# A four-layer decoder in fp32 halves: order of level products, weight splits and copies of k in its two recurrent layers

## The chip, the cores and the metric

The kernel runs on one core of one Trainium2 chip. The metric is the device time of one execution in microseconds (us). Three executions of the kernel before were timed; another was profiled. TensorE's granted clock was at full speed (1.00 of 2.4 GHz) over the whole profiled span.

## The reference

256 tokens of 1024 features go through four layers. Each layer is a mixer and an MLP with squared ReLU, each behind an RMS norm and each added back to x; a last norm ends it.

```python
for i in range(DEPTH):                      # DEPTH = 4
    mixer, j = i % 3, i // 3
    h = rmsnorm(x, norm_mix[i])
    if mixer == 0:   y = hgrn2_mixer(h, a_w_in[j], lower_bounds[j], ...)   # layers 0 and 3
    elif mixer == 1: y = moba_mixer(h, ...)                                # layer 1
    else:            y = pool_mixer(h, ...)                                # layer 2
    x = x + y
    x = x + sqrelu_mlp(rmsnorm(x, norm_mlp[i]), mlp_w1[i], mlp_w2[i])
return rmsnorm(x, norm_final)
```

The change touches only the recurrent mixer, `hgrn2_mixer`. It projects h to q, f, v and a gate g (4 x 1024 columns). Then, with 8 heads of 128 features:

```python
q = silu(q)
log_f = logaddexp(log(lb), log1p(-lb) + log_sigmoid(f))    # lb is 0 in layer 0
k = (1 - lb) * sigmoid(-f)
# linear attention with decay: o[t] = sum over s <= t of (q[t] . k[s] exp(cumsum(log_f)[t] - cumsum(log_f)[s])) v[s]
o = rmsnorm(o, head_norm)
return (o * silu(g)) @ w_out
```

## The kernel before

**Numbers in halves.** Every weight arrives in fp32. ScalarE copies it to a rounded high part (`whi`, L1049) and VectorE subtracts that to get a low part (`wlo`, L1428); together this is a "split". Each product of x and a weight is three products on TensorE (high with high, low with high, high with low). Weights come in groups of 512 columns, a group in two units of 128 x 2048 elements (1 MB), into two buffers that alternate by group. SyncE loads a unit into `raw` when VectorE has split the unit of the same place two groups earlier. ScalarE may split a unit when the group that used its buffer has been used (`used`).

**Signals.** Each engine runs its own list of instructions, in order, and waits on semaphores. The order of the work on every engine is written out by hand; there is no planner. A wait holds up all that stands behind it on its engine.

**The recurrent mixer, in the order of TensorE.** Eight weight groups, `g0` to `g0+7`: f in two groups, q in two, v in two, the gate in two. f and v are computed with tokens on partitions ("W", 512-column products, L551 to L553), q and the gate with features on partitions ("T", 256-column products, L536 to L539). One call of `group` fills two PSUM banks; after each half bank (a "quarter") it calls a function that may put other work between.

- f (`g0`, `g0+1`) into acc[0] to acc[3].
- First q group (`g0+2`) into the two hb banks. Then `k_transposes` 0 and 1 (L773) from k to the two misc banks. In layer 0 two decay products (`e_step`, L790 and L791) follow.
- Second q group (`g0+3`), again into the hb banks: it needs the first q bank emptied by VectorE (`silu_z(4)`, L1566, the number is that of the bank in order), and from its 13th product on the second unit of the weights. Two decay products after its second quarter. Then (layer 3) two more, k transposes 2 and 3, decay products 4 and 5.
- v (`g0+4`, `g0+5`) and gate (`g0+6`, `g0+7`), 16 quarters of 12 or 24 products. The first v group takes both banks' first halves (weight unit 0) in quarters 0 and 1, then their second halves. Between the quarters stand the levels.

**The levels.** The attention with decay is cut into 2 sets of 4 heads ("quads") x 8 levels. Level n takes operands that VectorE multiplies from exponentials and q or k (`operands`, L1677 and L1679 for q and k), TensorE makes four 128x128 products (`level_product`, L802, into acc[2] or acc[3]), VectorE selects from the result by a mask (`select`, L1690 or L1692). The exponentials are those of decay sums: TensorE makes them by a product with 0/1 matrices (`e_step`, into acc[0] or acc[1]), ScalarE takes Exp (`ex_step`, L1200). With level n TensorE also makes decay products 6+2n and 7+2n; decay product i waits for the exponential of i-2, since they share a bank. `operands` of an even level wait for exponentials up to 2n+3, all operands from level 2 on for the product two levels earlier. Which level stands after which quarter is one list for TensorE, ScalarE and VectorE alike:

```python
after_quarter = [(0,), (1,), (2, 3), (4,), (5,), (6, 7), (8,), (9,), (10, 11), (12,), (13,), (14, 15), (), (), (), ()]   # L376
for level in after_quarter[quarters[0]]:
    level_step(level)                   # TensorE: L802, then two of L790/L791
```

After quarter 1 TensorE also makes the products of quad 0's diagonals (L813). VectorE computes `operands(0)` and `operands(1)` ahead of the quarters, then (layer 3) the low part of `g0+4`'s second unit, and after each level `operands` of the level two further on.

**The gates on ScalarE and VectorE.** From each bank of f: `gate_a` (ScalarE: copy L1128, Abs L1098, Exp L1100, Ln L1102; VectorE: L1536, and in layer 3 L1542, L1544, L1545, L1547, of which L1545 is the `turn` that releases ScalarE), `gate_b` (layer 3 only: Abs, Exp, Ln again, and L1554), `gate_c` (ScalarE L1140 and L1141, VectorE L1560). c is the half of the columns, t the token tile. In the second half (c = 1) splits and the emptying of q banks stand between:

```python
for c in range(2):                       # VectorE, L1612
    gate_a(c, 0)
    if c:
        split_unit(g0 + 3, 0)
        silu_z(4, q_bank(4))
    split_unit(g0 + 2 + c, 1)
    gate_a(c, 1)
    if c:
        silu_z(5, q_bank(5))
    gate_b(c, 0); gate_b(c, 1); gate_c(c, 0); gate_c(c, 1)
```

ScalarE has the same, with the split of `g0+4`'s first unit behind `gate_a(1, 1)` in layer 3. Then follow on ScalarE exponentials 0 and 1, two silus (`silu_a`: Abs, Exp, Ln; VectorE L1576; `silu_b`: Exp L1154; VectorE L1583), copies 0 and 1 of the transposed k (`kT_copy`, L1167), exponentials 2 and 3. The k transposes 2 and 3 on TensorE wait for copies 0 and 1, as they use the same banks.

Of the kernel before, what the change touches and what calls it, by code (L numbers as in the profile page):

```python
# [120 lines left out]
def build_decoder(nc, x, norm_mix, norm_mlp, norm_final, a_w_in, a_lower_bound, a_head_norm, a_w_out,  # L121
# [40 lines left out]
    with ctx:  # L162
# [165 lines left out]
        def free_count(layer):  # L328

            return {0: 0, 1: 12, 3: 24}[layer]  # L330
# [42 lines left out]

        after_quarter = [(0,), (1,), (2, 3), (4,), (5,), (6, 7), (8,), (9,), (10, 11), (12,), (13,), (14, 15), (), (), (), ()]  # L376


        def wait_level_taken(eng, j, level):
# [655 lines left out]
        def _(act):  # L1035
# [4 lines left out]
            def split_unit(g, u, it=None, n=2048, free=None):  # L1040

                loads = 16 * (g // 2 + 1)
                act.wait_ge(raw_in[g % 2][u], loads if it is None else 32 * it + loads)
                if free is not None:
                    act.wait_ge(unit_free, free)
                elif g >= 2:
                    signal, at, step = used(g - 2)
                    act.wait_ge(signal, at if it is None else step * it + at)
                act.activation(whi[:, g % 2, u, 0:n], raw[:, g % 2, u, 0:n], ACT.Copy).then_inc(hi_done, 1)  # L1049
# [54 lines left out]
            for layer in range(DEPTH):  # L1104
                n = mix_norm(layer)
                g0, b0 = first_group[f"in{layer}"], first_bank[f"in{layer}"]
# [16 lines left out]
                if layer % 3 == 0:  # L1123
                    def gate_a(c, t):
                        z = v[:, t, c * CH:(c + 1) * CH]
                        act.wait_ge(col_ready, n // 2 + 1)
                        act.wait_ge(bank_ready, b0 + 2 * c + t + 1)
                        ch.did(act.activation(z, acc[2 * c + t][:, :], ACT.Copy, scale=rcol[:, t:t + 1]))  # L1128
                        ch.settle()
                        ln_1p_exp(z, scratch[t][0])  # L1130
# [12 lines left out]
                    def silu_a(k, s, z):  # L1143

                        act.wait_ge(bank_free, free_count(layer) + k - 3)
                        done = k - 6
                        if 8 * j + done > 0:
                            act.wait_ge(silu_done, 8 * j + done)
                        t = scratch[s][0].rearrange("p (t x) -> p t x", t=TT)
                        ln_1p_exp(z, t)  # L1150
# [14 lines left out]
                    def kT_copy(k):  # L1165
                        act.wait_ge(kT_mm, 4 * j + k + 1)
                        act.activation(kq[:, k // 2, :, 2 * (k % 2):2 * (k % 2) + 2, :].rearrange("p t h x -> p h t x"),  # L1167
                                       misc[k % 2][:, :].rearrange("p (h t x) -> p h t x", h=2, t=TT), ACT.Copy)\
                            .then_inc(kT_sb, 1)

                    for c in range(2):
                        gate_a(c, 0)
                        if c:
                            split_unit(g0 + 3, 0)
                        split_unit(g0 + 2 + c, 1)
                        gate_a(c, 1)
                        if c and layer == 3:
                            split_unit(g0 + 4, 0)
                        gate_b(c, 0)
                        gate_b(c, 1)  # L1180
                        gate_c(c, 0)
                        gate_c(c, 1)
                    def q_bank(k):
                        h = 2 * (k % 2)
                        return qq[:, (k - 4) // 2, :, h:h + 2, :].rearrange("p t h x -> p t (h x)")
# [6 lines left out]
                    def ex_step(i):  # L1192
                        u, tile, pair = i // 4, i // 2 % 2, i % 2
                        act.wait_ge(e_mm, 32 * j + i + 1)
                        if u == 1:
                            act.wait_ge(silu_done, 8 * j + 2)
                        if u >= 2:
                            act.wait_ge(p_done, 16 * j + 2 * (u - 1))
                        to = E[u % 2].rearrange("p (l t h x) -> p h l t x", l=2, t=TT, h=4)
                        act.activation(to[:, 2 * pair:2 * pair + 2, :, tile, :],  # L1200
                                       acc[i % 2][:, :].rearrange("p (h l x) -> p h l x", h=2, l=2), ACT.Exp)\
                            .then_inc(ex_done, 1)
# [33 lines left out]

                    ex_step(0)
                    ex_step(1)
                    silu_a(4, 0, q_bank(4))
                    silu_a(5, 1, q_bank(5))  # L1240
                    kT_copy(0)
                    kT_copy(1)
                    if layer == 0:
                        split_unit(g0 + 4, 0)
                    ex_step(2)
                    ex_step(3)
                    silu_b(0)
                    silu_b(1)
                    split_unit(g0 + 4, 1)
# [171 lines left out]
        def _(dve):  # L1421
# [77 lines left out]
            def turn(ins):  # L1499
                ch.did(ins, gate_dve)  # L1500
                turns["dve"] += 1
# [5 lines left out]
            for layer in range(DEPTH):  # L1507
                n = mix_norm(layer)
                g0, b0 = first_group[f"in{layer}"], first_bank[f"in{layer}"]
# [16 lines left out]
                    column(n)  # L1526
                if layer % 3 == 0:
                    split_unit(g0 + 2, 0)
                    def gate_a(c, t):

                        cs = slice(c * CH, (c + 1) * CH)
                        z = v[:, t, cs]
                        s1, s2 = scratch[t]
                        after_act()
                        ch.settle()
                        ch.did(dve.scalar_tensor_tensor(out=s2, in0=z, scalar=0.0, in1=s1,  # L1536
                                                        op0=ALU.min, op1=ALU.subtract))
                        ch.settle()
                        if layer == 0:
                            turn(dve.tensor_tensor(v[:, t, cs], s2, z, ALU.subtract))  # L1540
                        else:
                            ch.did(dve.tensor_tensor(s2, s2, C1[:, cs], ALU.add))  # L1542
                            ch.settle()
                            ch.did(dve.tensor_tensor(v[:, t, cs], s2, z, ALU.subtract))  # L1544
                            turn(dve.tensor_tensor(s1, C0[:, cs], s2, ALU.subtract))  # L1545
                            ch.settle()
                            ch.did(dve.tensor_tensor(s2, s2, C0[:, cs], ALU.max))  # L1547
# [15 lines left out]
                    def silu_z(k, z):  # L1563

                        dve.wait_ge(bank_ready, b0 + k + 1)
                        ch.did(dve.tensor_tensor(z.rearrange("p t (h x) -> p h t x", h=2),  # L1566
                                                 hb[k % 2][:, :].rearrange("p (h t x) -> p h t x", h=2, t=TT),
                                                 rstd[:, :].rearrange("p (h t x) -> p h t x", h=1, t=TT)
                                                 .to_broadcast([P, 2, TT, P]), ALU.mult),
                               bank_free, free_count(layer) + k - 3)  # L1570
# [37 lines left out]
                    def q_bank(k):  # L1608
                        h = 2 * (k % 2)
                        return qq[:, (k - 4) // 2, :, h:h + 2, :].rearrange("p t h x -> p t (h x)")  # L1610

                    for c in range(2):  # L1612
                        gate_a(c, 0)
                        if c:
                            split_unit(g0 + 3, 0)
                            silu_z(4, q_bank(4))
                        split_unit(g0 + 2 + c, 1)
                        gate_a(c, 1)
                        if c:
                            silu_z(5, q_bank(5))  # L1620
                        gate_b(c, 0)
                        gate_b(c, 1)
                        gate_c(c, 0)
                        gate_c(c, 1)
# [13 lines left out]
                    if layer == 0:  # L1638
                        silu_a(0, q_bank(4))
                        silu_a(1, q_bank(5))  # L1640
                        split_unit(g0 + 4, 0)
                        silu_b(0, q_bank(4))
                        silu_b(1, q_bank(5))
                        silu_z(6, q_bank(6))
                        split_unit(g0 + 4, 1)
                        silu_z(7, q_bank(7))
                    else:
                        split_unit(g0 + 4, 0)
                        silu_a(0, q_bank(4))
                        silu_z(6, q_bank(6))  # L1650
                        silu_a(1, q_bank(5))
                        silu_z(7, q_bank(7))
                        silu_b(0, q_bank(4))
                        silu_b(1, q_bank(5))

# [386 lines left out]
```

## Time and profile before

| | |
|---|---|
| median of 3 executions | 1183.36 us (1183.33 to 1183.69) |
| the profiled execution, its own time | 1183.05 us |
| its span, first to last instruction | 1181.1 us |
| TensorE matmuls busy | 1165.9 us (99%), 6866 instructions |
| VectorE / ScalarE / GpSimd busy | 795.5 (67%) / 671.7 (57%) / 29.4 us (2%) |
| DMA | 202.92 MB, mean 172 GB/s |
| layer 0's recurrent mixer up to the levels' end | about 24 to 145 us of the span |
| layer 3's | about 834 to 968 us |

Times in the rows are microseconds from the start of the span. A matmul's length in the rows is longer than the distance to the next start, as matmuls overlap. The bracket at the end of a timeline row is the idle time of that engine ahead of the row, and what released it.

### The profile page before, as it was taken

How to read it: one execution, taken by the hardware profiler on the slowest of the kernel's cores; microseconds unless marked ns; L12 is line 12 of the kernel's file. 1: busy time of each engine (PE TensorE's matmuls, PEld its weight loads, DVE VectorE, ACT ScalarE, POOL GpSimd, SP SyncE). 2: the span in 40 equal slices, each digit the busy share in tenths (PEclk: the TensorE clock that was granted, in tenths of full speed). 3: DMA queues.
4: the chain of work that ended last, by engine and by line, in shares of the span. 5: the costliest groups of instructions: out<-in, count | busy, mean ns of one | idle time of the engine just before them, and what ended most of it. 6: DMA issues, size and time to landing. Idle time of an engine off the chain costs nothing.

```text
span 1181.1 us, 17225 instructions
## 1 busy us (share of the span) xinstructions
PE 1165.9 (99%) x6866; PEld 1031.4 (87%) x6866; DVE 795.5 (67%) x832; ACT 671.7 (57%) x793; POOL 29.4 (2%) x30
## 2 busy tenths in 40 slices
PE   8999999999999999999999999999999999999998
PEld 7989998888889989888887888888898999888886
DVE  6687777656656775755656875566788878665563
ACT  6965675544554545554455654456787566554453
POOL 3000000000001000000000000000000000000000
PEclk9999999999999999999999999999999999999999
DMA  9543335654456545645644546645533334655550
GB/s 345 178 143 107 109 107 182 228 196 167 188 217 179 172 137 173 215 179 183 213 172 155 205 175 214 213 144 213 176 116 135 107 108 125 201 200 188 176 197 36
DMA packets 86168, 202.92 MB, mean 172 GB/s; under 512 B 3309, under 2 KB 6455, under 8 KB 85856
## 3 DMA queue, kind: packets, MB, share of 16 engines
q1 hardware_dynamic: 86080, 202.10, 49.9%
q8 instruction: 40, 0.66, 0.2%
q14 instruction: 16, 0.13, 0.0%
q0 software_dynamic: 32, 0.03, 0.0%
HBM read 201.04 MB, written 1.08 MB: 171 GB/s over the span
## 4 chain that ended last, share of the span: by engine, by line
PE 92%; ACT 3%; DVE 3%; issue 1%; DMA 1%; POOL 0%; SPq 0%; DVEq 0%; ACTq 0%
PE misc L592 10%; PE hb L592 10%; PE acc L644 10%; PE acc L645 10%; PE acc L646 10%; PE misc L597 5%; PE hb L597 5%; PE hb L536 4%; PE hb L538 4%; PE hb L539 4%; PE acc L802 2%; PE hb L553 2%; PE hb L551 2%; PE hb L552 2%; PE acc L790 1%; PE acc L791 1%
## 5 line engine op out<-in xcount | busy, mean ns | idle before, releaser
L1428 DVE TENSOR_TENSOR wlo<-raw,whi 128x2048 fp32r<-128x2048 f32 x185 | 421.1, 2303 | 141.5 <-ACT whi L1049 141.4
L1049 ACT ACTIVATE whi<-raw 128x2048 fp32r<-128x2048 f32 x185 | 346.5, 1906 | 122.3 <-PE acc L646 103.1
L644 PE MATMUL acc<-whi,arena_r 128*128 128x512 f32 x512 | 199.9, 390 | 0.0
L645 PE MATMUL acc<-wlo,arena_r 128*128 128x512 f32 x512 | 199.5, 390 | 0.0
L646 PE MATMUL acc<-whi,arena_r 128*128 128x512 f32 x512 | 199.2, 389 | 0.0
L592 PE MATMUL misc<-xhl,whi 128*128 128x512 f32 x512 | 122.7, 390 | 0.1
L592 PE MATMUL hb<-xhl,whi 128*128 128x512 f32 x512 | 122.7, 390 | 0.0
L646 PEld LDWEIGHTS acc<-whi,arena_r 128*128 128x128 f32 x512 | 96.1, 188 | 20.2
L644 PEld LDWEIGHTS acc<-whi,arena_r 128*128 128x128 f32 x512 | 96.2, 188 | 19.2
L592 PEld LDWEIGHTS misc<-xhl,whi 128*128 128x128 f32 x512 | 95.3, 188 | 20.1 <-DVE arena L1902 0.7
L645 PEld LDWEIGHTS acc<-wlo,arena_r 128*128 128x128 f32 x512 | 96.2, 188 | 18.8
L592 PEld LDWEIGHTS hb<-xhl,whi 128*128 128x128 f32 x512 | 94.3, 188 | 18.4
L536 PE MATMUL hb<-xhl,whi 128*128 128x256 f32 x352 | 102.9, 292 | 1.8 <-DVE arena L1566 1.0
L539 PE MATMUL hb<-xhl,wlo 128*128 128x256 f32 x352 | 99.6, 283 | 0.0
L538 PE MATMUL hb<-xhl,whi 128*128 128x256 f32 x352 | 99.5, 283 | 0.0
L1353 ACT ACTIVATE arena<-arena 128x512 f32<-128x512 f32 x64 | 40.4, 631 | 101.8 <-DVE arena L1907 101.8
L1895 DVE TENSOR_TENSOR arena_r<-arena,arena_r 128x512 fp32r<-128x512 f32 x64 | 43.9, 692 | 68.3 <-ACT arena_r L1356 68.3
L536 PEld LDWEIGHTS hb<-xhl,whi 128*128 128x128 f32 x352 | 67.4, 191 | 3.6 <-DVE arena L1566 1.3
L597 PEld LDWEIGHTS misc<-xhl,wlo 128*128 128x128 f32 x512 | 66.2, 191 | 2.8
L538 PEld LDWEIGHTS hb<-xhl,whi 128*128 128x128 f32 x352 | 67.4, 192 | 1.1 <-issue 1.0
L597 PEld LDWEIGHTS hb<-xhl,wlo 128*128 128x128 f32 x512 | 65.9, 191 | 2.4
L597 PE MATMUL hb<-xhl,wlo 128*128 128x256 f32 x512 | 67.8, 284 | 0.0
(255 smaller groups left out, 1797.3 us busy)
## 6 DMA issues: line engine op xcount, KB each, us to landing
raw<-in_mlp_w_dram SPq DMA_DIRECT2D x128, 1024.0 KB, 5.4
raw<-in_a_w_in_dram SPq DMA_DIRECT2D x32, 1024.0 KB, 5.4
raw<-in_b_w_qkv_dram SPq DMA_DIRECT2D x12, 1024.0 KB, 6.7
raw<-in_a_w_out_dram SPq DMA_DIRECT2D x8, 1024.0 KB, 5.0
raw<-in_b_w_out_dram SPq DMA_DIRECT2D x4, 1024.0 KB, 5.0
arena<-in_x_dram SPq DMA_DIRECT2D x2, 512.0 KB, 4.9
arena<-in_decay_dram SPq DMA_DIRECT2D x1, 1024.0 KB, 12.1
arena<-bias_rows SPq DMA_DIRECT2D x1, 1024.0 KB, 10.7
```

Source lines behind the costliest of these rows:

```text
L536: pe.matmul(o, h, x_[0][:, kt, :], start=kt == 0 and half == 0, stop=False, skip_group_check=True)
L538: pe.matmul(o, h, x_[1][:, kt, :], start=False, stop=False, skip_group_check=True)
L539: mm = pe.matmul(o, l, x_[0][:, kt, :], start=False, stop=kt == KT - 1, skip_group_check=True)
L592: return pe.matmul(out_banks[f][:, :], w_k(whi, g, kt, f * P, (f + 1) * P), xhl[:, kt, :, :], start=kt == 0, stop=False, skip_group_check= ...
L597: return pe.matmul(out_banks[f][:, 0:SEQ], w_k(wlo, g, kt, f * P, (f + 1) * P), xh[:, kt, :], start=False, stop=kt == KT - 1, skip_group_c ...
L644: pe.matmul(o, ys, h, start=first and kt == 0, stop=False, skip_group_check=True)
L645: pe.matmul(o, ys, l, start=False, stop=False, skip_group_check=True)
L646: mm = pe.matmul(o, yl, h, start=False, stop=last and kt == 3, skip_group_check=True)
L1049: act.activation(whi[:, g % 2, u, 0:n], raw[:, g % 2, u, 0:n], ACT.Copy).then_inc(hi_done, 1)
L1353: act.activation(act_s[:, i, :], act_u[:, i, :], ACT.Square)
L1428: dve.tensor_tensor(wlo[:, g % 2, u, 0:n], raw[:, g % 2, u, 0:n], whi[:, g % 2, u, 0:n].bitcast(F32), ALU.subtract).then_inc(lo_done, 1)
L1895: dve.tensor_tensor(hl[:, par, 2 * i:2 * i + 2, :], act_s[:, i, :].rearrange("p (a b) -> p a b", a=2), hh[:, par, 2 * i:2 * i + 2, :].bitc ...
```

## The change

Three things are moved; nothing is added or left out.

1. The list of levels: levels 0 and 1 both stand behind the second quarter of v, none behind the first. This holds for both recurrent layers and all three engines.
2. Layer 3, second half of the gates. ScalarE splits the first unit of `g0+3` ahead of `gate_a(1, 0)` instead of behind it. VectorE empties q bank 4 and makes that unit's low part ahead of `gate_a(1, 0)`; the low part of the second unit goes inside that gate, between L1544 and L1545; bank 5 is emptied behind it, ahead of `gate_a(1, 1)`.
3. Layer 3, after the gates. ScalarE: exponentials 0 and 1, copy 0 of k, first silu, copy 1, exponentials 2 and 3, second silu (before: both silus, both copies, exponentials 2 and 3). VectorE empties banks 6 and 7 both between the two silus' steps (before: one behind each).

Layer 0 keeps its orders in 2 and 3.

```diff
-        after_quarter = [(0,), (1,), (2, 3), (4,), (5,), (6, 7), (8,), (9,), (10, 11), (12,), (13,), (14, 15), (), (), (), ()]
+        after_quarter = [(), (0, 1), (2, 3), (4,), (5,), (6, 7), (8,), (9,), (10, 11), (12,), (13,), (14, 15), (), (), (), ()]
...
# ScalarE
                     for c in range(2):
+                        if c and layer == 3:
+                            split_unit(g0 + 3, 0)
                         gate_a(c, 0)
-                        if c:
+                        if c and layer == 0:
                             split_unit(g0 + 3, 0)
                         split_unit(g0 + 2 + c, 1)
                         gate_a(c, 1)
...
                     ex_step(0)
                     ex_step(1)
-                    silu_a(4, 0, q_bank(4))
-                    silu_a(5, 1, q_bank(5))
-                    kT_copy(0)
-                    kT_copy(1)
                     if layer == 0:
+                        silu_a(4, 0, q_bank(4))
+                        silu_a(5, 1, q_bank(5))
+                        kT_copy(0)
+                        kT_copy(1)
                         split_unit(g0 + 4, 0)
-                    ex_step(2)
-                    ex_step(3)
+                        ex_step(2)
+                        ex_step(3)
+                    else:
+                        kT_copy(0)
+                        silu_a(4, 0, q_bank(4))
+                        kT_copy(1)
+                        ex_step(2)
+                        ex_step(3)
+                        silu_a(5, 1, q_bank(5))
                     silu_b(0)
                     silu_b(1)
...
# VectorE
-                    def gate_a(c, t):
+                    def gate_a(c, t, between=lambda: None):
...
                             ch.did(dve.tensor_tensor(v[:, t, cs], s2, z, ALU.subtract))
+                            between()
                             turn(dve.tensor_tensor(s1, C0[:, cs], s2, ALU.subtract))
...
                     for c in range(2):
-                        gate_a(c, 0)
-                        if c:
+                        if c and layer == 3:
+                            silu_z(4, q_bank(4))
                             split_unit(g0 + 3, 0)
-                            silu_z(4, q_bank(4))
-                        split_unit(g0 + 2 + c, 1)
-                        gate_a(c, 1)
-                        if c:
+                            gate_a(1, 0, lambda: split_unit(g0 + 3, 1))
                             silu_z(5, q_bank(5))
+                            gate_a(1, 1)
+                        else:
...
                         silu_a(0, q_bank(4))
                         silu_z(6, q_bank(6))
+                        silu_z(7, q_bank(7))
                         silu_a(1, q_bank(5))
-                        silu_z(7, q_bank(7))
                         silu_b(0, q_bank(4))
                         silu_b(1, q_bank(5))
```

## Rows read from the trace of the kernel before

**Rows 1.** The page: busy time of each engine.

```profile
PE 1165.9 (99%) x6866; PEld 1031.4 (87%) x6866; DVE 795.5 (67%) x832; ACT 671.7 (57%) x793; POOL 29.4 (2%) x30
```

**Rows 2.** TensorE's waits over the span: total, times, longest.

```profile
PE acc L802 <- DVE arena L1679: 1.2, 1, 1.2
```

**Rows 3.** Timeline, TensorE, layer 0 around levels 0 and 1: start, length.

```profile
64.08 0.50 PE L551 MATMUL hb<-whi,xhl 128*128 128x512 f32 x1 [0.20 <-DVE arena L1566]
...
66.69 0.39 PE L553 MATMUL hb<-whi,xhl 128*128 128x512 f32 x1
68.30 1.16 PE L802 MATMUL acc<-arena 128*128 128x128 f32 x8 [1.23 <-DVE arena L1679]
69.21 0.36 PE L790 MATMUL acc<-decay,arena_r 128*128 128x256 f32 x1
...
70.21 0.39 PE L551 MATMUL hb<-whi,xhl 128*128 128x512 f32 x1
...
76.49 0.47 PE L551 MATMUL hb<-whi,xhl 128*128 128x512 f32 x1
```

**Rows 4.** Timeline, VectorE, layer 0, the same stretch.

```profile
66.14 0.68 DVE L1566 TENSOR_TENSOR arena<-hb,rstd 128x512 f32<-128x512 f32 x1
...
67.56 0.68 DVE L1679 TENSOR_TENSOR arena<-hn,arena 128x512 f32<-128x512 f32 x1
...
68.77 0.69 DVE L1679 TENSOR_TENSOR arena<-hn,arena 128x512 f32<-128x512 f32 x1
...
72.77 0.68 DVE L1679 TENSOR_TENSOR arena<-arena 128x512 f32<-128x512 f32 x1
```

**Rows 5.** Timeline, ScalarE, layer 0: exponentials 6 and 7.

```profile
69.95 1.09 ACT L1200 ACTIVATE arena<-acc 128x512 f32<-128x512 f32 x2 [2.69 <-PE acc L791]
```

**Rows 6.** Timeline, TensorE, layer 3, from k transposes 0 to the third v quarter.

```profile
869.80 1.04 PE L773 MATMUL misc<-ident,arena 128*128 128x128 f32 x8
871.86 0.39 PE L536 MATMUL hb<-xhl,whi 128*128 128x256 f32 x1 [1.02 <-DVE arena L1566]
...
873.28 0.28 PE L539 MATMUL hb<-xhl,wlo 128*128 128x256 f32 x1
874.06 0.38 PE L536 MATMUL hb<-xhl,whi 128*128 128x256 f32 x1 [0.50 <-DVE wlo L1428]
...
886.30 1.12 PE L773 MATMUL misc<-ident,arena 128*128 128x128 f32 x8
...
888.25 0.40 PE L551 MATMUL hb<-whi,xhl 128*128 128x512 f32 x1
...
899.38 0.47 PE L551 MATMUL hb<-whi,xhl 128*128 128x512 f32 x1
```

**Rows 7.** Timeline, VectorE, layer 3, second half of the gates and operands of level 0.

```profile
866.98 0.69 DVE L1544 TENSOR_TENSOR arena<-arena 128x512 f32<-128x512 f32 x1
...
868.92 2.28 DVE L1428 TENSOR_TENSOR wlo<-raw,whi 128x2048 fp32r<-128x2048 f32 x1
871.12 0.68 DVE L1566 TENSOR_TENSOR arena<-hb,rstd 128x512 f32<-128x512 f32 x1
871.72 2.28 DVE L1428 TENSOR_TENSOR wlo<-raw,whi 128x2048 fp32r<-128x2048 f32 x1
...
890.41 0.68 DVE L1679 TENSOR_TENSOR arena<-hn,arena 128x512 f32<-128x512 f32 x1
```

**Rows 8.** Timeline, ScalarE, layer 3: splits, second silu, copies, exponentials 2, 3, 6, 7.

```profile
865.40 3.70 ACT L1049 ACTIVATE whi<-raw 128x2048 fp32r<-128x2048 f32 x2
...
883.73 0.61 ACT L1098 ACTIVATE arena<-arena 128x512 f32<-128x512 f32 x1
...
885.58 1.07 ACT L1167 ACTIVATE arena<-misc 128x512 f32<-128x512 f32 x2
886.53 1.09 ACT L1200 ACTIVATE hn<-acc 128x512 f32<-128x512 f32 x2
...
894.05 1.14 ACT L1200 ACTIVATE arena<-acc 128x512 f32<-128x512 f32 x2
```

More of the change, by code:

```diff
@@ L1612, in _ @@
                     for c in range(2):
-                        gate_a(c, 0)
-                        if c:
+                        if c and layer == 3:
+                            silu_z(4, q_bank(4))
                             split_unit(g0 + 3, 0)
-                            silu_z(4, q_bank(4))
-                        split_unit(g0 + 2 + c, 1)
-                        gate_a(c, 1)
-                        if c:
+                            gate_a(1, 0, lambda: split_unit(g0 + 3, 1))
                             silu_z(5, q_bank(5))
+                            gate_a(1, 1)
+                        else:
+                            gate_a(c, 0)
+                            if c:
+                                split_unit(g0 + 3, 0)
+                                silu_z(4, q_bank(4))
+                            split_unit(g0 + 2 + c, 1)
+                            gate_a(c, 1)
+                            if c:
+                                silu_z(5, q_bank(5))
                         gate_b(c, 0)
```

## The prediction

> **What bounds the kernel now.** I read the page's busy shares first: TensorE is busy 99% of a 1181.1 us span [rows 1], so nothing that shortens VectorE or ScalarE work counts by itself; only pauses of TensorE can be given back. The view of waits, for TensorE alone, lists them, each with what released it, as the wait of L802 for an operand of VectorE's [rows 2]; those inside the two recurrent layers (layers 0 and 3) lie where the change works. The timeline then shows where each is. In layer 0 the first level product (L802) starts at 68.30, though the last matmul of the first quarter of v had started at 66.69 [rows 3]; it waits for its operands, which VectorE finishes at 67.56 + 0.68 = 68.24 [rows 4]. In layer 3 the second q group pauses twice: before its first product at 871.86, for the bank that VectorE empties at 871.12, and before its 13th at 874.06, for the low part of the weights, ready at 871.72 + 2.28 = 874.00 [rows 6, 7]. Three waits, in three places, and all three end on VectorE.
>
> A matmul row's length overstates: 0.39 us is given for a 512-column product whose successor starts 0.23 later [rows 3]. So I count pauses from start to start. Layer 0: 68.30 - (66.69 + 0.23) = 1.38, where the bracket says 1.23. Layer 3: the second pause is 874.06 - (873.28 + 0.12) = 0.66, bracket 0.50; the restart costs 0.1 more (the product after a pause takes about 0.1 longer to be followed). By the brackets alone the three pauses are 1.23 + 1.02 + 0.50 = 2.75 us, by starts about 3.4. I take the starts, since the next instruction's start is when TensorE goes on. The choice matters: 0.2% of the time, about what a measurement of this kernel can tell from no change, is 2.4 us, and the brackets alone would put the gain, less the new wait found below, at that bound. The Trainium skill (Perfetto Trace Analysis, Summary: the profiler window per engine type) says that the end of a TensorE instruction is an estimate of the profiler's. By it the lengths and the brackets are not to be added up; the trace agrees, with 0.39 us of length on 0.23 of spacing.
>
> **Part 1: levels 0 and 1 after the second quarter of v, in both recurrent layers.** Nothing is added or removed; TensorE takes the second quarter directly after the first, then level 0, its two decay products, level 1, its two, then the diagonals as before. Layer 0, step by step. The second quarter can start at 66.92. Its bank must be emptied by VectorE: 66.14 + 0.68 = 66.82 [rows 4], so it is free by 0.1 us; the nearest thing to a new wait, and worth 0.1 at most. Twelve products of 0.23 bring it to 69.65. Level 0 wants operands ready at 68.24, level 1 those ready at 68.77 + 0.69 = 69.46 [rows 4]: both are there. From the rows, a level takes 69.21 - 68.30 = 0.91 and its decay products 70.21 - 69.21 = 1.00 [rows 3]; two levels end at 73.4, and the diagonals bring the third quarter to 75.1, where it is 76.49 today [rows 3]. Gain 1.35.
>
> What is late next? ScalarE's exponentials of decay products 6 and 7 come 1.3 later than today, and level 2's operands need them. ScalarE begins 69.95 - 69.21 = 0.74 after the products and takes 1.09 for two [rows 3, 5]; with the products at 70.55 they are done at 72.4; VectorE does select and operands in 0.6 + 1.3 and ends near 73.7, where today it ends at 72.77 + 0.68 = 73.45 [rows 4]. TensorE asks at 75.1 + 2.85 = 78.0. Cover: 4 us. The second exponential pair must also free its bank: needed at 72.3, there at 71.9. I cost it at nothing. From the third quarter on ScalarE and VectorE run behind TensorE's products, so they move with it. No transfer of weights stands among TensorE's waits, and the splits that free the raw buffers for the next loads come no later than now.
>
> **Part 2: layer 3, splits between the gates.** On VectorE the emptying of q bank 4 goes ahead of the second half's gates. That bank is complete 48 products of 0.12 before the transposes of 869.80, at 864.0 [rows 6], so it is empty by 864.9 instead of 871.8. The split of the first weight unit goes ahead of the gate on both engines; even where ScalarE runs it today it would end at 867.3 [rows 8], and VectorE's 2.28 after that at 869.6. TensorE asks after its eight transposes, at about 870.7. First pause gone: 1.15 (bracket 1.02). The second unit's split goes between the third and the fourth VectorE step of the gate. The third step is at 866.98 [rows 7]; ScalarE's gate now comes one split later, half of 3.70 = 1.85 [rows 8], so the step ends at 869.5. ScalarE's split of that unit ends where it does today, 865.40 + 3.70 = 869.1. VectorE's part runs 869.5 to 871.8. TensorE asks 12 products after 870.7, at 872.2. Cover 0.4; second pause gone: 0.66 + 0.1. Gain so far 1.9. What is put later on VectorE is the end of the first gate (by about 3.5 us); ScalarE has its second gate and a split to do meanwhile, so no one waits for it, and the rest of the gates comes out 0.2 to 0.4 earlier than now, as VectorE no longer empties bank 5 in the middle of the chain.
>
> **Part 3: layer 3, copies of k ahead of the second silu.** With TensorE 1.9 earlier, the k transposes of 886.30 are wanted at 884.2 (there is 0.2 of waiting in today's row, [rows 6]). They need the copies that ScalarE makes at 885.58 [rows 8]; in the old order 2 us would go back here. In the new one ScalarE does one copy, the first silu (885.58 - 883.73 = 1.85 each, [rows 8]), the second copy, which ends at about 884.4, exponentials 2 and 3 until 885.4, then the second silu until 887.2. The transposes and the next decay products ask for these within 0.1 us of their being done. So the first v quarter starts at 888.25 - 2.1 = 886.15. The price is the second silu: 1.6 later. VectorE's step, ScalarE's exponential, VectorE's product and the level's operands (0.7 + 0.65 + 0.9 + 1.3) end at 890.9, against 890.41 + 0.68 = 891.1 today [rows 7]. TensorE would ask at 889.0 in the old order and wait 1.9; after two quarters it asks at 886.15 + 24 x 0.23 = 891.7. That is what part 1 is worth in layer 3: by itself nothing (today's level 0 starts without a pause), but it holds the gain of parts 2 and 3. Cover 0.8. Then ScalarE's work (a split, two copies, two exponentials, a split) is not earlier than today, as it hangs on that silu: exponentials 6 and 7 stay at 894.05 [rows 8], the first done at 894.65, and TensorE wants its bank for product 8 at 891.7 + 0.9 + 1.0 + 0.8 = 894.4. A new wait of 0.3. The third quarter starts at 897.5, where it is 899.38 [rows 6]. Gain 1.8 to 1.9.
>
> **Sum.** 1.35 + 1.85 = 3.2 us. The profiled execution took 1183.05 by its own time (span 1181.1), which is 0.3 below the median of 1183.36; the sum is made against the rows of that execution and taken off the median: **1180.2 us**. Upper bound of the gain: all pauses by starts and no new one, 1.4 + 1.25 + 0.75 + 0.2 = 3.6. Lower bounds are the rivals.
>
> **Rivals.** *A, a new wait in layer 3.* Four covers there are under 1 us: the weights (0.4), the k copies (0), the operands of level 0 (0.8), the bank of exponential 6 (-0.3). If the stretch from the second silu to the operands takes as long as today, where ScalarE starts it at 883.73 and the operands are there at 891.1, 7.4 us, then they come at 892.7, 1.0 late. For it: I have taken the copies and exponentials out from its middle, but their hand-overs are guessed from rows with other neighbours. Gain 3.2 - 1.0 = 2.2: 1181.1. *B, only layer 0 gains,* or layer 3 alone: the pauses of layer 3 turn into waits of equal length at the k transposes or the levels, as they would if the copies came no earlier than now: 1183.36 - 1.35 = 1182.0. Against it: the copy is moved by a whole silu. If layer 0's wait moved instead, 1181.5. The change would there not do what it says. *C, slower.* One mechanism: levels 0 and 1 have been brought together, so level 2's operands start a quarter later, and VectorE or ScalarE may have split work in front of them. In layer 0 the chain from decay product 6 (69.21) to those operands (73.45) takes 4.2 us [rows 3, 4], and it may take 78.0 - 70.55 = 7.4 in the new order before it decides. If ScalarE's split and two of VectorE's (1.85 + 2 x 2.28 = 6.4) all fell in front of it, 10.6 us, level 2 would wait 3.2 in each layer: in sum 6.4 lost against 3.2 gained, 1186.6. Against it: in layer 0 VectorE's split of that time starts before the products (it follows the operands of level 1, ending near 71.7), and the next waits for the third quarter in the written order.
>
> **Chances.** Forecast 0.65; A 0.20; B and its twin 0.11; C 0.04. The range goes from the upper bound of the gain, 1179.6, to B at 1182.1, with C and part of the tail left out. Below 1181.0, faster by over 0.2%, lie the forecast and about a third of A: 0.71. Between that and no difference lie the rest of A and B: 0.25. Slower: 0.04.
>
> **What would show it.** In the changed profile, right if: the waits view of TensorE has no L802 of over 0.2 in layer 0, and two v quarters stand back to back from 66.9 to 69.6 (part 1); the second q group of layer 3 starts near 870.7 less 1.4 with no bracket, and its 13th product follows the 12th by 0.12 (part 2); the k transposes follow the decay products with no more than 0.2 between them (part 3); the first L802 of layer 3 follows its quarter at once, and 0.1 to 0.4 stands before decay product 8. Wrong if a bracket of 0.5 or more, released by VectorE's operands (L1679) or ScalarE's exponentials (L1200), stands before any level product from 0 to 5, or if layer 0's pause reappears before the second quarter.

## The result, and the profile after

In eight executions each the changed kernel took 1179.61 us (median; 1179.17 to 1180.27) and the kernel before 1183.03 (1182.52 to 1183.69): ratio 0.9971, 95% interval 0.9962 to 0.998. That is 3.4 us, 0.29%. The forecast was 1180.2, with a range of 1179.6 to 1182.1. The measured median lies 0.01 inside the range's lower edge, and the first three executions, the profiled one among them, lie below it (1179.17, 1179.37, 1179.43). Against the 1183.36 that the forecast started from, those three gained 4.0 us.

The waits of TensorE in the changed profile, over the whole span: total, times, longest.

```profile
PE hb L676 <- POOL ones L1995: 1.8, 1, 1.8
PE hb L997 <- ACT arena_r L1338: 1.5, 1, 1.5
PE acc L987 <- DVE xhl L1449: 1.0, 1, 1.0
...
PE acc L790 <- ACT arena L1202: 0.3, 1, 0.3
PE hb L536 <- DVE wlo L1437: 0.3, 1, 0.3
...
PE hb L551 <- DVE arena L1576: 0.2, 1, 0.2
```

The row of L802 [rows 2] is gone, and so are the 1.0 before the second q group and one of the two waits for weights [rows 6]. One row is new: a decay product (L790) that waits for an exponential (L1202; L1200 before). The others lie outside the change.

TensorE's timeline in layer 0 answers to [rows 3]. The first row is the start of the first v quarter, the second the last product of the second quarter.

```profile
63.51 0.50 PE L551 MATMUL hb<-whi,xhl 128*128 128x512 f32 x1 [0.23 <-DVE arena L1576]
...
68.95 0.39 PE L553 MATMUL hb<-whi,xhl 128*128 128x512 f32 x1
69.18 1.05 PE L802 MATMUL acc<-arena 128*128 128x128 f32 x8
69.99 0.37 PE L790 MATMUL acc<-decay,arena_r 128*128 128x256 f32 x1
...
74.55 0.48 PE L551 MATMUL hb<-whi,xhl 128*128 128x512 f32 x1
```

Two quarters stand back to back, and level 0 follows 0.23 behind the last product. From the first v quarter to the third it is 74.55 - 63.51 = 11.04 us, where it was 76.49 - 64.08 = 12.41 [rows 3]: 1.37 less.

Layer 3, TensorE, answers to [rows 6]. The first row here is the start of the first q group.

```profile
856.36 0.28 PE L536 MATMUL hb<-xhl,whi 128*128 128x256 f32 x1
...
867.87 1.04 PE L773 MATMUL misc<-ident,arena 128*128 128x128 f32 x8
868.66 0.36 PE L536 MATMUL hb<-xhl,whi 128*128 128x256 f32 x1
...
869.93 0.28 PE L538 MATMUL hb<-xhl,whi 128*128 128x256 f32 x1
870.05 0.28 PE L539 MATMUL hb<-xhl,wlo 128*128 128x256 f32 x1
870.17 0.28 PE L536 MATMUL hb<-xhl,whi 128*128 128x256 f32 x1
...
882.14 1.07 PE L773 MATMUL misc<-ident,arena 128*128 128x128 f32 x8
...
884.04 0.40 PE L551 MATMUL hb<-whi,xhl 128*128 128x512 f32 x1
...
891.35 1.05 PE L802 MATMUL acc<-arena 128*128 128x128 f32 x8
892.73 0.39 PE L790 MATMUL acc<-decay,arena_r 128*128 128x256 f32 x1 [0.32 <-ACT arena L1202]
...
895.50 0.47 PE L551 MATMUL hb<-whi,xhl 128*128 128x512 f32 x1
```

The second q group starts 0.79 behind the transposes and its 13th product 0.12 behind its 12th: both pauses are gone. Before the decay product at 892.73 stands the new one. A level's products take 0.81 elsewhere and 892.73 - 891.35 = 1.38 here, so by starts it is 0.57. In the profile of before, the same stretch began with this row:

```profile
858.28 0.28 PE L536 MATMUL hb<-xhl,whi 128*128 128x256 f32 x1
```

So it was 899.38 - 858.28 = 41.10 and is 895.50 - 856.36 = 39.14 now: 1.96 less. With layer 0, 3.33 us.

These two stretches were read in every profile of the study, since little else in the kernel moves: from the first 512-column product (12.5 us into the span before) to the first v quarter of layer 0 it is 51.59 to 51.64 (51.22 in one version that changes it on purpose), between the two stretches 781.8 (once 781.9), and behind the second 281.7. What does vary is the start, up to that first product: 10.9 to 13.1 us over twelve profiles, 12.49 in the profile of before and 11.89 in that of after. The spans of the two profiles differ by 3.9 us, and 0.6 of it is this start. Part of it is how long ScalarE waits there for the first unit of weights, 0.5 us in the shortest start, 1.3 in the changed profile and 2.0 before. In the profile with the longest start (the gates alone, below) that wait is only 0.9, but eight transposes of x take 1.91 us there and 1.04 in the changed profile. The executions that were not profiled have no such breakdown.

### The profile page after: what moved, and what is told of

Read it like the earlier page. It is cut to its first block, busy times and chain, and to the rows that moved or that the text cites. A ratio compares the mean times of both kernels' runs of the same rounds, so it can differ in the third digit from the quotient of the medians.

```text
span 1177.2 us, 17225 instructions
## 1 busy us (share of the span) xinstructions
PE 1165.2 (99%) x6866; PEld 1031.9 (88%) x6866; DVE 795.8 (68%) x832; ACT 671.8 (57%) x793; POOL 29.4 (2%) x30
## 4 chain that ended last, share of the span: by engine, by line
PE 91%; ACT 4%; DVE 3%; issue 1%; DMA 0%; POOL 0%; ACTq 0%; DVEq 0%
PE misc L592 10%; PE hb L592 10%; PE acc L644 10%; PE acc L645 10%; PE acc L646 10%; PE misc L597 5%; PE hb L597 5%; PE hb L538 3%; PE hb L539 3%; PE hb L536 3%; PE acc L802 2%; PE hb L551 2%; PE hb L553 2%; PE hb L552 2%; PE acc L790 1%
## 6 DMA issues: line engine op xcount, KB each, us to landing
arena<-in_decay_dram SPq DMA_DIRECT2D x1, 1024.0 KB, 13.1
```

## The experiments

Each kernel was timed beside the kernel before on the same chip. "Layer 0" is the stretch from the first v quarter to the third, "layer 3" that from the first q group to the third v quarter, in us.

| kernel | median | before beside it | ratio (95%) | layer 0 | layer 3 |
|---|---|---|---|---|---|
| before | | | | 12.41 | 41.10 |
| changed | 1179.61 | 1183.03 | 0.9971 (0.9962 to 0.998) | 11.04 | 39.14 |
| levels_only | 1181.68 | 1182.94 | 0.9989 (0.998 to 0.9998) | 11.06 | 40.81 |
| no_levels | 1183.35 | 1182.94 | 1.0001 (0.9992 to 1.001) | 12.46 | 42.51 |
| no_copies | 1181.06 | 1182.94 | 0.998 (0.9971 to 0.9989) | 11.07 | 40.34 |
| gates_only | 1182.66 | 1182.94 | 0.9996 (0.9987 to 1.0005) | 12.46 | 40.62 |
| two_extra | 1180.15 | 1183.19 | 0.9973 (0.9961 to 0.9984) | 11.05 | 39.60 |
| no_gates | 1181.72 | 1183.19 | 0.9987 (0.9978 to 0.9996) | 11.01 | 40.72 |
| late_split | 1178.91 | 1183.19 | 0.9964 (0.995 to 0.9978) | 11.02 | 38.50 |
| no_levels_again | 1183.0 (1 run) | 1183.19 | | 12.45 | 42.46 |
| three_extra | 1181.13 | 1183.22 | 0.9984 (0.9974 to 0.9993) | 11.03 | 40.34 |
| four_extra | 1183.02 | 1183.22 | 0.9997 (0.9987 to 1.0007) | 11.03 | 42.58 |

**The theory and its rival.** Theory: the three parts lean on each other. The gates (part 2 of the change) remove the pauses, the copies (part 3) keep the pause from coming back at the k transposes, and the levels (part 1) keep it from coming back at level 0. Rival: each part removes its own pause and could be had alone. Five kernels tell them apart.

*The levels alone.*

```diff
# the kernel before
-        after_quarter = [(0,), (1,), (2, 3), (4,), ...
+        after_quarter = [(), (0, 1), (2, 3), (4,), ...
```

> The kernel before with the new list of levels alone. Theory (the parts lean on each other): layer 0 gives its whole 1.37 us, layer 3 nothing, since level 0 there started without a pause: third v quarter of layer 0 1.4 earlier counted from the first quarter, that of layer 3 within 0.1 of before counted from the first q group; gain 1.4 us in all. Rival (each part gives its own, independently): the same 1.4. A second rival, that the list of levels is worth something in layer 3 by itself, would give over 1.6.

Layer 0 gave 1.35. Layer 3 gave 0.29, where I expected nothing. The profile of before has the reason: level 0 of layer 3 did wait there, though no row has a bracket.

```profile
890.78 0.39 PE L553 MATMUL hb<-whi,xhl 128*128 128x512 f32 x1
891.15 1.16 PE L802 MATMUL acc<-arena 128*128 128x128 f32 x8
892.06 0.36 PE L790 MATMUL acc<-decay,arena_r 128*128 128x256 f32 x1
...
893.09 0.39 PE L551 MATMUL hb<-whi,xhl 128*128 128x512 f32 x1
...
895.84 1.05 PE L802 MATMUL acc<-arena 128*128 128x128 f32 x8
896.65 0.37 PE L790 MATMUL acc<-decay,arena_r 128*128 128x256 f32 x1
```

The first quarter with level 0 takes 892.06 - 888.25 [rows 6] = 3.81 us, the second with level 1 takes 896.65 - 893.09 = 3.56, with the same instructions: 0.25 more. Level 0 starts 0.37 behind the last product of v instead of 0.23, 0.06 behind the end of its operands (890.41 + 0.68 = 891.09, [rows 7]), just as in layer 0 (68.30 behind 68.24); and its products take 0.91 instead of 0.81, as they do behind layer 0's pause. So this is a pause of 0.14 and a restart of 0.1. It has no row in the view of waits because the last v product's written length, 0.39 on a spacing of 0.23, covers it. With the new list these operands have a second quarter to come in.

*All but the levels.*

```diff
# the changed kernel
-        after_quarter = [(), (0, 1), (2, 3), (4,), ...
+        after_quarter = [(0,), (1,), (2, 3), (4,), ...
```

> The changed kernel with the old list of levels. Theory: layer 0 loses 1.37 and gets its pause before level 0 back. In layer 3 TensorE asks for level 0 at 886.9 of the changed profile's clock and the operands are there at 889.0: a new pause of 1.9 to 2.1 before level 0, and the wait before decay product 8 (0.32) goes; the third quarter comes 1.8 later. Only 0.2 of the 3.3 us is left. Rival (independent parts): layer 3 keeps its 1.95, so 2.0 us are left.

The independent rival falls: nothing is left of layer 3's gain. But the theory missed as well. The stretch is 42.51 where the expectation comes to 41.0 (39.14 + 1.8): 1.4 worse than before the change. The waits show the pause as forecast (one row with two waits of L802, layer 0's 1.2 and layer 3's 2.1):

```profile
PE acc L802 <- DVE arena L1696: 3.3, 2, 2.1
```

What was not forecast stands in the stretches behind it (columns: stretch, length, busy time and count of TensorE, weight loads, VectorE, ScalarE, GpSimd, then the granted clock, the DMA share and GB/s):

```profile
891.00:893.00 2.00, 1.54 (x13) 1.54 (x14) 2.00 (x4) 2.00 (x5) 0.00 (x0) 0.99 0.01 4
893.00:895.00 2.00, 2.00 (x8) 1.78 (x8) 2.00 (x2) 2.00 (x3) 0.00 (x0) 0.50 0.04 8
895.00:897.00 2.00, 2.00 (x7) 1.55 (x6) 2.00 (x2) 0.57 (x2) 0.00 (x0) 0.65 0.56 97
```

A clock of 0.50 is 1.2 GHz. In the timeline of the same kernel the spacing of the products doubles, and then halves again:

```profile
894.21 0.63 PE L552 MATMUL hb<-wlo,xhl 128*128 128x512 f32 x1
894.64 0.63 PE L553 MATMUL hb<-whi,xhl 128*128 128x512 f32 x1
...
896.60 0.39 PE L552 MATMUL hb<-wlo,xhl 128*128 128x512 f32 x1
896.83 0.40 PE L553 MATMUL hb<-whi,xhl 128*128 128x512 f32 x1
```

0.43 from start to start at the lower level, 0.23 at the higher one. The quarter took 3.97 us and not 2.75.

*All but the copies.* ScalarE in layer 3:

```diff
# the changed kernel
-                        kT_copy(0)
                         silu_a(4, 0, q_bank(4))
+                        silu_a(5, 1, q_bank(5))
+                        kT_copy(0)
                         kT_copy(1)
                         ex_step(2)
                         ex_step(3)
-                        silu_a(5, 1, q_bank(5))
```

and on VectorE bank 7 is emptied behind the second silu's step again.

> The changed kernel with the old order after the gates in layer 3: both silus, both copies of k, exponentials 2 and 3, and one bank emptied behind each silu step. Theory: the k transposes 2 and 3, asked for at 882.1 of the changed profile's clock, wait for copies that end at 883.8 and 884.3: a pause of about 1.7 us there, then none at decay product 8; the third quarter 1.5 later, 1.8 us of the gain left in all. Rival (independent parts): only the 0.2 us that stood before the transposes comes back, 3.1 us left.

```profile
PE misc L773 <- ACT arena L1167: 1.6, 1, 1.6
```

The pause is where it was expected, and 1.2 of layer 3's 1.96 us go back (40.34); I expected 1.5. No wait before decay product 8 is left, as expected. The rival, 0.2, falls.

*The gates alone*, that is, neither new levels nor new copies:

> The kernel before with the new order of splits and bank emptying in the second half of layer 3's gates alone. Theory: both pauses of the second q group go (1.9 us), and a pause of about 1.7 us before k transposes 2 takes their place; level 0's operands come just in time. Gain 0.45 us in all, all of it in layer 3. Rival (independent parts): 1.9 us.

Layer 3 gave 0.48. The same wait of 1.6 at L773 stands there, and L802 has only layer 0's 1.2. By its time this kernel can't be told from before, though the two pauses that it removes are worth about 2.0 by starts.

*All but the gates.* The order of splits and bank emptying of before, levels and copies new.

> The changed kernel with the old order of splits and bank emptying among the gates of layer 3 (levels and copies stay new). Theory: both pauses of the second q group are back (1.0 and 0.5 by the brackets), the wait of 0.2 before the k transposes goes, the second silu comes 1.3 later than before and is covered by the two quarters; a wait of 0.1 before decay product 8 or 9. Layer 3 gains 0.3 to 0.5 against before, as with the list of levels alone (0.29): the new order of the copies is worth 0.2 at most by itself. In all 1.7 to 1.9 us faster than before. Rival: copies cost here what they save with the gates (second silu later), layer 3 gains nothing, 1.3 in all.

40.72 in layer 3, 0.38 less than before and 0.09 less than the levels alone. Without the gates, the copies add a tenth of a microsecond; without both gates and levels they were not tried.

So in layer 3 the gates alone gave 0.48, the levels alone 0.29, all three parts 1.96. Pair by pair: gates and levels without copies 0.76, levels and copies without gates 0.38, gates and copies without levels 1.41 lost. Only all three together hold the whole gain.

**How much cover is left, and do waits add up?** Extra VectorE operations were put between the second silu and the operands of level 0 in layer 3:

```diff
# the changed kernel, VectorE
                         silu_b(0, q_bank(4))
                         silu_b(1, q_bank(5))
+                        spare = carve(11776, 512)
+                        for _ in range(2):
+                            ch.settle()
+                            ch.did(dve.tensor_tensor(spare, spare, spare, ALU.max))
```

> The changed kernel with two extra VectorE operations of 128x512 (some 0.72 us each, into a region that nothing reads) in layer 3 between the second silu and the operands of level 0. They leave the output as it is. Theory: level 0's operands have a cover of 0.5 us in the changed profile, so level 0 starts 0.9 to 1.0 us late; but the pause before decay product 8 is set by ScalarE's own list, which does not wait for VectorE there, so that pause (0.57 by starts) is taken up by the new one: the third quarter comes 0.5 later. Rival (waits add up): 0.9 to 1.0 later. Rival 2 (the cover is larger, as in the prediction, 0.8): 0.2 later.

Level 0 starts 6.46 us behind the first v quarter and not 5.48, so 0.98 late; the stretch grows by 0.46 (39.60). The pause before decay product 8 is gone, taken up by the new one. The cover was 0.5 and not the 0.8 of the prediction: in the changed profile the last of the operands is this row of VectorE's, which ends at 889.00, and level 0 starts at 889.52.

```profile
888.31 0.69 DVE L1696 TENSOR_TENSOR arena<-hn,arena 128x512 f32<-128x512 f32 x1
```

**The clock.** First the kernel without the levels once more:

> The changed kernel with the old list of levels once more, one look. In the first look a pause of 2.1 us before level 0 of layer 3 was followed by 3.5 us in which the granted clock read 0.50, and the quarter after it took 3.97 us instead of 2.75. Theory: the fall of the clock follows the pause but not in every execution; the 11 times of the kernel spread over 2.9 us, where the others spread over 1.0 to 1.4. If the clock falls again, the stretch from the first q group to the third v quarter is near 42.5; if not, near 41.0. Rival: the slow quarter had another cause (transfers, a bank), and shows again at a clock of 1.00.

The pause of 2.1 is there again, the clock reads 0.50 from 891 to 893, and the stretch is 42.46. Both profiles show the fall. The executions bear out the guess that some escape it. The fall in the first profile takes 2.00 x 0.50 + 2.00 x 0.35 = 1.7 us of full clock (the rows above), 0.0014 of the span, so an execution with it can't have a mean clock of 1.000. Four of the eleven executions of no_levels have that mean (1182.17, 1183.18, 1183.30 and 1183.35 us), and had no such fall; the two with 0.998 took 1183.89 and 1184.08. The other five read 0.999, which decides nothing: behind TensorE's last products the clock is at 0.50 as well, for 3.1 us of the changed profile's span and 0.8 us of the one of before. So the fall comes in some executions and not in others, and the median of 1183.35 mixes both.

Then the pause was lengthened in another arrangement, with the new levels, by three and by four extra operations:

> As with two extra VectorE operations, but three; the output stays as it is. Theory of the waits: each operation is 0.72 us, so level 0 of layer 3 pauses 1.7 us by starts (1.0 with two), less the 0.57 before decay product 8: the stretch from the first q group to the third v quarter goes from 39.14 (changed kernel) to 40.3. Theory of the clock: a pause of 1.5 to 1.7 was followed by no fall of the granted clock elsewhere (k transposes, 1.6 by the bracket), so none here. Rival: the clock falls here too, and the stretch is over 41.

> As with two extra VectorE operations, but four; the output stays as it is. Theory: level 0 of layer 3 pauses 2.4 us by starts, more than in the kernel without the list of levels (2.1 by the bracket), and the granted clock falls behind it as it did there: on top of 40.3 + 0.7 = 41.0 for the stretch come 1 to 2 us, so 42 to 43, and the times spread more than those of the kernel with three. Rival (the slow stretch there came from something else, such as the second quarter standing behind level 0): 41.0 at a clock of 1.00.

Three: a pause of 1.6 by the bracket, clock 1.00, stretch 40.34, as expected. Four: 2.3, and the granted clock behind it

```profile
892.00:894.00 2.00, 1.62 (x7) 1.62 (x8) 2.00 (x4) 0.61 (x1) 0.00 (x0) 0.59 0.05 12
894.00:896.00 2.00, 2.00 (x13) 2.00 (x12) 2.00 (x2) 0.60 (x1) 0.00 (x0) 0.55 0.00 0
896.00:898.00 2.00, 2.00 (x20) 2.00 (x19) 2.00 (x2) 1.15 (x3) 0.00 (x0) 1.00 0.49 116
```

with a stretch of 42.58. Eight of its ten executions have a mean clock of 0.998, and all ten of the kernel with three have 0.999 or 1.000. One operation of 0.7 us more cost 2.24 us of the stretch and 1.9 of the median. The rival, that the order of level 0 and the second quarter made the slow stretch, falls, since here the order is the new one.

**A version that goes further.** The profile shows what holds the new pause: ScalarE has 1.93 us of split in front of the exponentials that TensorE waits for.

```profile
889.31 1.08 ACT L1202 ACTIVATE arena<-acc 128x512 f32<-128x512 f32 x2
890.26 1.93 ACT L1049 ACTIVATE whi<-raw 128x2048 fp32r<-128x2048 f32 x1
892.07 1.10 ACT L1202 ACTIVATE arena<-acc 128x512 f32<-128x512 f32 x2
```

```diff
# the changed kernel, ScalarE and VectorE, layer 3: first unit of the second v group behind level 0's work
-                        if quarter % 2 == 0 and quarter < 14:
+                        if quarter % 2 == 0 and quarter < 14 and (quarter or layer == 0):
                             split_unit(g0 + 5 + quarter // 4, quarter // 2 % 2)
...
+                            if layer == 3 and level == 0:
+                                split_unit(g0 + 5, 0)
# VectorE, layer 0
+                        silu_z(6, q_bank(6))
                         split_unit(g0 + 4, 0)
                         silu_b(0, q_bank(4))
                         silu_b(1, q_bank(5))
-                        silu_z(6, q_bank(6))
```

> The changed kernel with two more moves. Layer 3: the split of the first unit of the second v group comes behind exponentials 6 and 7 on ScalarE and behind the operands of level 2 on VectorE. Layer 0: q bank 6 is emptied ahead of the low part of the first v unit, not behind the silus. Theory: the pause before decay product 8 (0.57 by starts) goes and nothing takes its place, since the split's weights are first used behind quarter 3; the pause of 0.23 before the first v quarter of layer 0 goes. 0.8 us faster than the changed kernel, 4.2 faster than before. Rival: the split comes 1.8 later and its low part delays select and operands of level 3, so that level 3 waits 0.5 or more and layer 3 gains nothing.

Layer 3 is 38.50, 0.64 less than in the changed kernel, and in layer 0 the stretch ahead of the first v quarter is 51.22 and not 51.62. In ScalarE's timeline the split now follows the exponentials:

```profile
891.43 1.09 ACT L1202 ACTIVATE arena<-acc 128x512 f32<-128x512 f32 x2 [0.68 <-PE acc L791]
892.40 1.92 ACT L1049 ACTIVATE whi<-raw 128x2048 fp32r<-128x2048 f32 x1
894.21 1.08 ACT L1202 ACTIVATE hn<-acc 128x512 f32<-128x512 f32 x2
```

No bracket is left in TensorE's rows of the two stretches. By the stretches it is 1.06 us faster than the changed kernel (0.64, 0.40 and 0.02), by the medians 0.7. The ratio to before is 0.9964 (0.995 to 0.9978); this interval overlaps that of the changed kernel, so by the times alone the two can't be told apart, and the gain rests on the stretches of one profile each.

## Why the prediction was right or wrong

**Direction and the main mechanism: right.** Faster by over 0.2%, by TensorE's own pauses, and the three parts hold one another as described. Two steps of the mechanism missed: that level 0 of layer 3 starts without a pause today, and what its pause would cost without the levels.

**The step that failed: the upper bound of the gain, 3.6, from which the range's lower edge of 1179.6 was made.** It was to hold "all pauses by starts and no new one", but it left out part of the pauses that the kernel before had: "today's level 0 starts without a pause" put layer 3's level 0 at nothing, and it had 0.14 of pause and 0.1 of restart; the first pause of the second q group was taken as 1.15 and was 1.27. The version without the new wait (late_split) gained 12.41 - 11.02 = 1.39 in layer 0 and 41.10 - 38.50 = 2.60 in layer 3, together 3.99: about that is what the pauses in the two stretches were worth. On top, the edge left nothing for what differs between executions, which is about 1 us: the eight of before run from 1182.52 to 1183.69, and the three that the forecast started from are the slowest three of the eight. So the first three executions of the changed kernel fell below the edge, and that the median of eight lies inside by 0.01 is luck.

**The sum.** It said 3.2, the stretches gave 3.33 and the medians 3.4. Part of that closeness is luck too, as two of its errors cancelled (below).

**The terms, one by one.**
- Part 1, layer 0: 1.35 forecast, 1.37 measured. The second quarter's bank, free by a guessed 0.1, made no wait with a bracket. The operands of level 2 made none either, as worked out.
- Part 1, layer 3: "by itself nothing" was 0.29, and 0.25 of it was the pause without a bracket at level 0. The prediction used 0.91 for the products of a level, a figure read behind a pause; without one they take 0.81.
- Part 2: both pauses gone, as forecast. From the transposes to the first product of the second q group it was 871.86 - 869.80 = 2.06 and is 0.79: 1.27, forecast 1.15. The second pause with its restart was 0.79, forecast 0.76. VectorE's split inside the gate ran in this order; its L1553 is the old L1544.

```profile
866.89 0.69 DVE L1553 TENSOR_TENSOR arena<-arena 128x512 f32<-128x512 f32 x1
867.50 2.29 DVE L1437 TENSOR_TENSOR wlo<-raw,whi 128x2048 fp32r<-128x2048 f32 x1
```

It ended at 869.79, and TensorE asked for it at 870.17: cover 0.38, forecast 0.4.
- Part 3: the k transposes made no pause, copy 1 ended 0.1 ahead of the transposes that it lets go. From the first q group to the first v quarter the gain was 29.97 - 27.68 = 2.29, where the prediction had 2.1.
- Cover of level 0's operands: 0.8 forecast, 0.5 measured; enough.
- The new wait before decay product 8: in its place and released by what was named. Its size was 0.57 by starts, 0.3 forecast: TensorE arrived earlier than worked out by 0.3, and ScalarE's list did not move. So the two errors of 0.3 (level 0's pause in layer 3, this wait) cancelled, and the 0.1 by which the sum was short is in the main the larger gain ahead of v.

**The rivals.** A, a wait taking 1 us back: only 0.57 came, at a place for which the forecast's own sum had 0.3. B, only one layer gaining: ruled out by 1.37 and 1.96. C, level 2 waiting: no row of it. That the parts hold one another was right. The price without the levels was too low: the prediction had TensorE wait 1.9 at level 0 and stopped there, while in the profile of the kernel without them layer 3 lost 3.37 us (42.51 - 39.14), as the clock fell behind that pause.

**Starts or brackets.** The choice of starts was right: the brackets of the pauses removed sum to 2.75 us, less the new 0.32 is 2.4; by starts 3.3 was found. But it was applied only where a bracket stood, and the pause at level 0 of layer 3 had none.

## What to carry to other kernels

When one engine is busy 99% of the time, removing a pause is worth nothing until you have followed the engine to its next wait with the gain in hand: here the next wait stood 12 us on, at the k transposes, and the one after it at level 0. Order the other engines' lists by when the busy engine will ask after the change, and check each cover against that clock. Look for the longest operation that stands in front of a short one that is asked for; moving one split behind two exponentials gave 0.6 us more. Look for pauses that have no bracket too, by comparing the same group of instructions at two places from start to start. And give a range what the executions themselves differ by, even when every term of the sum is a row.

## What the runs showed of the hardware that was not expected

- In three profiles a pause of TensorE of 2.1, 2.1 and 2.3 us was followed by a granted clock of 0.50, 1.2 GHz, for some 3 us; pauses of 1.6 us (twice before the k transposes, once before level 0) and shorter ones were not. The fall cost about 1.5 us beyond the pause: 42.5 where 41.0 was worked out. The pause alone does not decide it: at least four of eleven executions of the same kernel had no such fall. What else decides it was not tested. The Trainium skill (TensorE: Matmul & The Clock Gate, What's actually happening) says that activity releases a throttle and that the default is half the clock. The rows agree as far as they go, with 1.00 under dense products and 0.50 behind those pauses.
- A pause of TensorE can stand in a trace without a bracket, as the 0.14 us at level 0 of layer 3 did: a 512-column product is written with 0.39 us and followed after 0.23. The restart behind it cost another 0.1 (together 3.81 us for what takes 3.56 one quarter later).
- Two pauses in a row don't add up where the second waits for an engine that runs by itself: 0.98 us of delay at level 0 cost 0.46, as the wait before decay product 8 (0.57) went in exchange.
